# Feed-forward stages with seven block products per pair in place of eight

### What does this kernel compute?

```python
D_MODEL, SEQ, CTX_LEN, DEPTH, D_FF = 1024, 1024, 256, 2, 2816

def swiglu(h, w_in, w_out):
    gate, up = jnp.split(h @ w_in, 2, axis=-1)
    return (jax.nn.silu(gate) * up) @ w_out

for i in range(DEPTH):
    ...                       # mixer of the layer, added to x
    x_lat = x_lat + m_lat[5] * swiglu(modulate(rmsnorm(x_lat, norm2_g[i]), m_lat[3], m_lat[4]), ffn_w_in[i], ffn_w_out[i])
    if need_ctx:              # first layer alone
        x_ctx = x_ctx + m_ctx[5] * swiglu(modulate(rmsnorm(x_ctx, norm2_g[i]), m_ctx[3], m_ctx[4]), ffn_w_in[i], ffn_w_out[i])
```

### What was edited?

The first two pairs of each stage stay ordinary products. For the other twenty the product of a pair (256 rows of weights, 1024 features, the stage's tokens) is cut into 2x2 blocks: `a11`, `a12` (gate tile, first and second half of the features), `a21`, `a22` (up tile), and the activations into quarters by feature half and token half. Seven products of a half-length contraction on half the tokens, of sums of weight blocks and sums of quarters, give gate and up. VectorE forms four weight sums per pair, the low parts of seven 128x512 blocks, and adds up the seven results from four places in PSUM; ScalarE makes the high parts. The quarter sums `t1` to `t4` are made once per stage, in the room of x and h, during the ordinary pairs. x is therefore stored to memory by the stage before and read back, and the hidden tiles go through memory too: all output products now follow after all pairs, in the plain form of `product` in both layers. The modulation rows are summed in sixteen of the first stage's pairs, eight each. Some semaphores are released between stages. The diff, cut to its core:

```diff
+class Seven:
+    ORDER = ("b11", "t3", "t2", "t1", "b21", "t4", "b22")
+    BANK_OF = (0, 1, 2, 3, 0, 1, 3)
+    OPENS = (True, True, True, True, False, False, False)
+    def __init__(self, k, layer):
+        self.tokens = T if layer == 0 else LAT
+        self.half = h = self.tokens // 2
+        self.banks, self.cols = (1, h) if h <= BANK else (2, h // 2)
...
+        self.s_raw = [a11, a21, a11, self.s1[:, :], a12, a22, a12]
+    def pieces(self, k, j):
+        b = self.BANK_OF[j] * self.banks
+        return [(k.bank[:, b + n, 0:self.cols], n * self.cols) for n in range(self.banks)]
...
-def ffn(k, layer):
+def ffn_by_seven(k, layer):
...
         @block.sync
+            def load_a(s, n):
+                if n:
+                    e.wait_ge(s_lo_done, 7 * n + (0, -1)[s])
+                else:
+                    e.wait_ge(k.split_lo[s], s0)
+                e.dma_start(k.w[s][:, :], d["weights"][s0 + n, s]).then_inc(k.w_full[s], 16)
...
+            for n in range(LAST):
+                if spread_rows and n:
+                    for j in range(PER_PAIR * (n - 1) + 2, min(PER_PAIR * n + 2, ops)):
+                        load_row(j)
+                store(n, 0)
+                load_a(1, n + 2)
+                load_a(0, n + 2)
+                store(n, 1)
+            for g in range(2):
+                e.wait_ge(p_done, 7 * LAST + g + 1)
+                load_hid(g)
+            e.wait_ge(p_done, 7 * LAST + 4)
+            for part in range(3):
+                load_x(part)
...
         @block.tensor
+            def pair(n, first=False):
+                for j in range(7):
+                    e.wait_ge(s_lo_done, of(n, 7, j + 1))
...
+                    if j == 4:
+                        e.wait_ge(head, of(n, 1, 1))
+                    if j == 5:
+                        e.wait_ge(mix, of(n, 7, U7))
...
+                    if j == 6:
+                        e.wait_ge(mix, of(n, 7, C22))
...
+                    for kk in range(KH):
+                        if first and j in AT:
+                            e.wait_ge(t_lo_done, AT[j] + kk + 1)
+                        c1 = kk * P
+                        for p, (a, b) in enumerate(((f.s_hi[j], f.q_hi[j]), (f.s_lo[j], f.q_hi[j]), (f.s_hi[j], f.q_lo[j]))):
+                            for out, c in f.pieces(k, j):
+                                mm = e.matmul(out, a[:, c1:c1 + P], b[:, kk, c:c + f.cols], start=(opens and kk == 0 and p == 0),
+                                              stop=(kk == KH - 1 and p == 2), skip_group_check=not opens)
+                    mm.then_inc(p_done, 1)
+            plain_ahead()
+            plain_behind()
+            pair(0, True)
+            with e.Fori(0, LAST) as i:
+                pair((i, 1))
+            for g in range(GROUPS):
+                e.wait_ge(hid_lo_done, HG * (g + 1))
...
+                    product(k, e, m // half, k.acc[s], HG, rhs, N, at=m % half * P, stride=half * P).then_inc(k.acc_full[s], 1)
...
         @block.vector
+            def weights_lo(n, j):
+                e.wait_ge(s_hi_done, of(n, 7, j + 1))
+                e.tensor_tensor(f.s_lo[j][:, :], f.s_raw[j], f.s_hi[j][:, :].bitcast(F32), ALU.subtract).then_inc(s_lo_done, 1)
+            def outer_sums(n, first=False):
+                for s in range(2):
+                    e.wait_ge(k.w_full[s], of(n, 16, 16 * (s0 + 1)))
...
+                e.tensor_tensor(f.s1[:, :], f.a21, f.a22, ALU.add).then_inc(s_done, 1)
+                e.wait_ge(s_done, of(n, 4, 1))
+                e.tensor_tensor(f.a21, f.a11, f.a21, ALU.subtract).then_inc(s_done, 1)
...
+            def upper(n, first=False):
+                e.wait_ge(p_done, of(n, 7, 3))
+                e.wait_ge(head, of(n, 1, 1))
+                bank_sum(f.u, f.u, 2).then_inc(mix, 1)
+                e.wait_ge(mix, of(n, 7, U))
...
+                bank_sum(f.c22, f.u, 1).then_inc(mix, 1)
...
+            def body(n, following, first=False, two=None):
+                row = (lambda q: row_sum(two[0], two[1], q)) if two else (lambda q: None)
+                row(0)
+                row(1)
+                outer_sums(following)
+                weights_lo(following, 0)
+                weights_lo(following, 1)
+                inner_sum(following)
+                upper(n, first)
+                row(2)
+                row(3)
+                weights_lo(following, 2)
+                lower_right(n)
+                row(4)
+                row(5)
+                weights_lo(following, 3)
+                weights_lo(following, 4)
+                last_sum(following)
+                row(6)
+                row(7)
+                left_hidden(n, first)
+                weights_lo(following, 5)
+                upper_right(n)
+                weights_lo(following, 6)
+                right_hidden(n)
...
 def even_out(k):
+                    e.dma_start(d["x_mid"][:, i * 2 + s, :], k.x[:, i * 2 + s, :]).then_inc(k.x_stored, 16)
...
-        ffn(k, 0)
+        ffn_by_seven(k, 0)
         rg_lru(k)
-        ffn(k, 1)
+        ffn_by_seven(k, 1)
```

More of the change, by code:

```diff
@@ L208, in sem, with stage_sem, clear_past, release_past @@
         return self.ctx.enter_context(self.nc.semaphore(name))
+    def stage_sem(self, name):
+        made = self.nc.alloc_semaphore(name=name)
+        self.past.append(made)
+        return made
+    def clear_past(self, e):
+        for made in self.past:
+            e.sem_clear(made)
+    def release_past(self):
+        for made in self.past:
+            self.nc.release_semaphore(made)
+        self.past = []
 def load_pair(k, e, p):
@@ L261, in product @@
     return mm
[L264 to L285, removed]
 FIRST_ORDER = [(kk, s) for kk in range(KT - 2) for s in range(2)] + [(kk, s) for s in range(2) for kk in (KT - 2, KT - 1)]
@@ L2147, in ffn @@
[L2147 to L2154, removed]
+    f = Seven(k, layer)
@@ new lines, in ffn_by_seven @@
+    N, H, KH = f.tokens, f.half, f.kh
+    norm = Norm(k, 2 * layer + 1, rr_at=f.rr_at)
+    who = [(0, 0, LAT), (1, LAT, T)][:1 + (N > LAT)]
+    segments = lambda h: [(p, max(a, h * H), min(b, (h + 1) * H)) for p, a, b in who if a < (h + 1) * H and b > h * H]
+    PLAIN = 2
+    LAST = HT - PLAIN - 1
+    s0 = w0 + PLAIN
+    out_pair = w0 + HT
+    hid_pair = [k.at(f"hid_pair{layer}_{n}", H0 + n * KH * T, [P, 2, HG, T], F32R) for n in range(2)]
+    hid_hi, hid_lo = [pair[:, 0] for pair in hid_pair], [pair[:, 1] for pair in hid_pair]
@@ L2155, in ffn @@
+    hid_raw = [k.at(f"hid_raw{layer}_{n}", H0 + n * KH * T + HG * T, [P, HG, T]) for n in range(2)]
+    assert 2 * HG * T == KH * T
+    sq = k.at("sq_ffn", R0, [P, 2, T])
     rows = gate_rows(k, layer, 5)
     half = KT // 2
[L2157 to L2184, removed]
+    sem = lambda name: (k.sem if last else k.stage_sem)(f"f{layer}_{name}")
@@ new lines, in ffn_by_seven @@
+    s_done, s_hi_done, s_lo_done, p_done = sem("s_done"), sem("s_hi"), sem("s_lo"), sem("products")
+    old_scaled, step_back, columns = sem("old_scaled"), sem("step_back"), sem("columns")
+    scaled_done, b_hi_done, b_lo_done = sem("scaled"), sem("b_hi"), sem("b_lo")
+    plain_full, plain_free, plain_stored = [sem(f"plain_full{s}") for s in range(2)], [sem(f"plain_free{s}") for s in range(2)], sem("plain_stored")
+    b12_read, t_sum, t_hi_done, t_lo_done = sem("b12_read"), sem("t_sum"), sem("t_hi"), sem("t_lo")
@@ new lines, in ffn_by_seven @@
+    head, gate, mix = sem("head_copied"), sem("gate_silu"), sem("mixed")
+    hid_stored, hid_hi_done, hid_lo_done = sem("hid_stored"), sem("hid_hi"), sem("hid_lo")
+    hid_in, x_back = [sem(f"hid_in{n}") for n in range(2)], [sem(f"x_back{n}") for n in range(3)]
+    ends = sem("stored" if last else "cleared")
+    X_PARTS = ((0, 2), (2, KH), (KH, KT))
+    U, U7, C22, C21, HID1, C12, HID2 = range(1, 8)
+    T3, T2, T1, T4 = 1, 2, 3, 5
+    AT = {T3: 0, T2: KH, T1: 2 * KH, T4: 3 * KH}
+    step_bias = k.cc[:, 0:2 * KH].rearrange("p (w c) -> p w c", w=2)
@@ new lines, in load_x, with load_row @@
+            def load_x(part):
+                m0, m1 = X_PARTS[part]
+                e.dma_start(k.x[:, m0:m1, 0:N], d["x_mid"][:, m0:m1, 0:N]).then_inc(x_back[part], 16)
+            def load_row(j):
+                if j >= 2:
+                    e.wait_ge(late_used, used0 + j - 1)
+                e.dma_start(late[j % 2][:, :], d["ada_rows"][j if j < 2 * LATE else j - 2 * LATE]).then_inc(late_landed[j % 2], 16)
+            load_next(k, e, w0)
+            if spread_rows:
+                e.wait_ge(k.stat_full, norm.n + 1)
+                for j in range(2):
+                    load_row(j)
@@ new lines, in _ @@
+            for g in range(2):
[4 more added lines that the diff above has]
+                load_x(part)
+            for h in range(2):
+                store(LAST, h)
+            for g in range(GROUPS):
+                if g + 1 < GROUPS or not last:
+                    load_next(k, e, out_pair + g)
+                if g + 2 < GROUPS:
```

(256 more changed lines are left out.)

405 lines of the change are left out of this document (248 added, 157 removed).

### What does the profiler show before the change?

The page is one execution under the profiler, slowest core; times in us unless marked ns, Lnnn a source line. Parts: engine busy times, 40 slices in busy tenths (PEclk is TensorE's granted clock), DMA queues, the critical chain, the costliest instruction groups (busy, mean ns, idle before and its releaser), DMA issues. The chain is left out here.

```text
span 3293.9 us, 37847 instructions
## 1 busy us (share of the span) xinstructions
PE 3142.9 (95%) x14662; PEld 2506.0 (76%) x14662; DVE 1802.1 (55%) x2632; ACT 913.8 (28%) x1047; POOL 464.7 (14%) x426
## 2 busy tenths in 40 slices
PE   7999997999768999999999999999989999999999
PEld 6788854555656888888888887778768888888887
DVE  5767465675885344444444456677782433323333
ACT  4211144444112221111111112578752211111111
POOL 1000013777221100000000012000032000000000
PEclk7999997999889999999999999999999999999999
DMA  5454300003112112222222221211122111111112
GB/s 198 158 185 149 132 1 1 1 1 124 73 45 109 42 52 77 77 76 76 76 76 76 83 90 48 84 41 32 45 79 83 45 46 50 51 45 51 45 51 76
DMA packets 72620, 234.78 MB, mean 71 GB/s; under 512 B 9831, under 2 KB 19431, under 8 KB 70856
## 3 DMA queue, kind: packets, MB, share of 16 engines
q1 hardware_dynamic: 47784, 168.85, 14.8%
q0 software_dynamic: 14240, 50.94, 4.7%
q10 hardware_dynamic: 10496, 13.63, 1.2%
HBM read 207.70 MB, written 25.69 MB: 71 GB/s over the span
## 5 line engine op out<-in xcount | busy, mean ns | idle before, releaser
L259 PE MATMUL bank<-h_pair,w_hi 128*128 128x512 f32 (+1 forms) x2064 | 532.8, 383 | 0.9 <-ACT ss_first L2256 0.9
L245 DVE TENSOR_TENSOR w_lo<-w_raw,w_hi 128x1024 fp32r<-128x1024 f32 x191 | 238.4, 1249 | 419.5 <-ACT w_hi L239 418.7
L259 PEld LDWEIGHTS bank<-h_pair,w_hi 128*128 128x128 f32 x2064 | 377.3, 188 | 77.9 <-issue 1.3
L239 ACT ACTIVATE w_hi<-w_raw 128x1024 fp32r<-128x1024 f32 x191 | 200.8, 1052 | 642.1 <-PE bank L259 261.5
L275 PE MATMUL bank<-h_pair,w_hi 128*128 128x512 f32 x1344 | 366.8, 394 | 0.0
L2012 DVE SCALAR_TENSOR_TENSOR x<-bank,c_mods,x 128x1024 f32<-128x1024 f32 (+1 forms) x280 | 273.8, 1007 | 103.6 <-PE bank L259 100.5
L259 PE MATMUL bank<-h_pair,w_lo 128*128 128x512 f32 (+1 forms) x1032 | 305.1, 382 | 0.0
L275 PEld LDWEIGHTS bank<-h_pair,w_hi 128*128 128x128 f32 x1344 | 227.9, 188 | 43.4
L259 PEld LDWEIGHTS bank<-h_pair,w_lo 128*128 128x128 f32 x1032 | 189.0, 188 | 38.3
L275 PE MATMUL bank<-h_pair,w_lo 128*128 128x512 f32 x672 | 208.3, 391 | 0.0
L275 PE MATMUL bank<-hid_pair,w_hi 128*128 128x512 f32 x704 | 193.0, 395 | 0.0
(11 more groups left out here) (434 smaller groups left out, 5447.9 us busy)
## 6 DMA issues: line engine op xcount, KB each, us to landing
w_raw<-in_weights SPq DMA_DIRECT2D x194, 512.0 KB, 3.3
ada_rows<-in_ada_rows POOLq DMA_DIRECT2D x86, 256.0 KB, 3.8
ada_early<-in_ada_early SPq DMA_DIRECT2D x48, 256.0 KB, 3.1
c_rows<-in_ada_rows POOLq DMA_DIRECT2D x42, 256.0 KB, 3.9
ada_w<-in_ada_w SPq DMA_DIRECT2D x16, 512.0 KB, 16.9
u_scratch<-uc POOLq DMA_DIRECT2D x12, 640.0 KB, 3.5
spec_lat<-f_spec ACTq DMA_DIRECT2D x4, 1792.0 KB, 7.2
h_spec<-spec_lat SPq DMA_DIRECT2D x2, 3584.0 KB, 12.9
```

Source lines behind the costliest of these rows:

```text
L239: e.activation(k.w_hi[s][:, :], k.w[s][:, :], ACT.Copy).then_inc(k.split_hi[s], 1)
L245: e.tensor_tensor(k.w_lo[s][:, :], k.w[s][:, :], k.w_hi[s][:, :].bitcast(F32), ALU.subtract).then_inc(k.split_lo[s], 1)
L259: mm = e.matmul(out[:, c:c + m], w[:, c1:c1 + P], x[:, c:c + m], start=(first and kk == 0 and n == 0), stop=(last and kk == kt - 1 and n = ...
```

### What were the times without the change?

| | |
|---|---|
| time, median of 3 (lowest, highest) | 3295.48 us (3294.86, 3296.53) |
| span of the profiled execution | 3293.9 us |
| TensorE busy | 3142.9 us (95%) |
| TensorE weight loads busy | 2506.0 us (76%) |
| VectorE busy | 1802.1 us (55%) |
| ScalarE busy | 913.8 us (28%) |
| DMA | 234.78 MB, mean 71 GB/s |

### Faster or slower?

Faster: a run takes 3.0% less time than it did.

The kernel takes 3198.09 us (median of 4, 3197.89 to 3200.67) against 3296.01 us for the kernel before on the same chip: a ratio of 0.9701, 95% interval 0.9687 to 0.9715. It is 98 us faster.

The account below looks back on a forecast made before the run. The prediction took TensorE's columns and instructions to bound both feed-forward stages: 3295.5 - 54 (second stage) - 50 (first stage) + 7 (output products, plain pairs) + 16 (once-per-stage costs) = about 3215 us, range 3188 to 3248.

Parts of the forecast that it names:

- The main cause: Both feed-forward stages: TensorE sets the time, only columns and instructions count; twenty of 22 pairs go from eight products to seven.
- The second stage: Second feed-forward stage: a pair falls from 96 instructions of 512 columns to 84, 21.8 to 19.0 us; 54 us won.
- The term of the first stage: First feed-forward stage: 168 instructions of 320 columns at 0.15 us, a pair 25.2 us after 27.7; 50 us won.
- The strongest case against it: First-stage block products: 0.19 us weight load paces every 320-column instruction, 84 us lost, about 3349 us; chance of slower 0.09.
- Some 8 us once per stage: Each stage: extra operations ahead of the norm, first block pair's waits, turn to outputs with hidden tiles and x read back.
- 7 for the output products and the ordinary pairs: First stage: output products lose the joined form, 176 steps x 0.03 us, plain pairs some 2 us; 7 us back.
- No wait in the steady state: Block pairs: buffers leave most products a distance of several, so no wait is expected in the steady state.
- The forecast route: First block pair of each stage: waits for its sums and the second weight load, within some 8 us per stage.
- VectorE's slack: First-stage pairs with eight row sums: VectorE busy some 19 us of a 25 us pair, 0.685 us per 512 columns.

### Why was the prediction nearly right, and where it missed?

**The main cause was right: seven products for eight, at TensorE's price.** The prediction said that TensorE, without gaps in both feed-forward stages before, would go on without gaps and gain the columns that twenty pairs per stage no longer stream. The kernel went from 3296 to 3198 us. With an eighth product put back into every pair and all else as in the changed kernel, it took 3321 us, and the stretches of the block pairs grew by 70.4 us in the first stage and 51.6 in the second, where columns and instructions at their measured distance give 70.4 and 54.4. Moving x and the hidden tiles through memory, putting the outputs last and forming sums on VectorE brought nothing of the gain; without the trade of seven products for eight they make the kernel 0.7% slower than before. By the distance between starts the products won 59.8 us in the first stage and 54.4 in the second. Of these 114 us, 15 and 7 were lost again in the two stages, and 5 came from a stop of the old kernel that is gone: about 97, against 97.3 in the two stages' stretches.

**The second stage was sized right.** Forecast: 54 us won by the products and 8 lost once, 46 net. Measured: 54.4 won and 6.8 lost, 47.6 net, and 6.1 of the 6.8 are the two waits in the first block pair. A pair is 84 instructions at 0.227 us instead of 96.

**The term of the first stage was mis-sized: 59.8 us of products, not 50.** The prediction put an instruction of 320 columns at 0.15 us, between 0.13 for one of 256 and 0.227 for one of 512. It takes 0.1467. The step that failed was to lean on the 256-column instruction: 0.0033 us too much on each of 3360 instructions is 11 us. Between 320 and 512 columns the price rises by 0.080 us for 192 columns, 0.417 ns each, which is one column per cycle at 2.4 GHz with the granted clock at 1.00, and leaves 0.013 us on top of either; by that line 256 columns would cost 0.120. They cost 0.133 ((1.76 - 6 x 0.2267) / 3), and 160 columns cost 0.112 where the line says 0.080. So the price leaves the line below 320 columns, and 320 lies clear of that.

**The strongest case against it, a weight load of 0.19 us pacing every instruction of 320 columns, did not occur.** The load's record is still 0.188 us long, but the loads overlap each other: starts are 0.1467 us apart in the changed kernel, and 0.112 apart with each of these instructions cut into two of 160 columns. The trace of the kernel before shows it already, in a run of forty products of 128 columns, each with its own load:

```profile
2064.41 4.66 PEld L329 LDWEIGHTS bank<-c_ident,c_ones 128*128 128x128 f32 x40
2064.63 4.63 PE L329 MATMUL bank<-c_ident,c_ones 128*128 128x128 f32 x40
```

Forty loads of 0.19 us stand in 4.66 us, and the products start 0.112 us apart, the same distance as with 160 columns. So there is a floor of 0.112 us, and 0.19 us was never the pace. The Trainium skill (TensorE: Matmul & The Clock Gate, section LDWEIGHTS (loading the stationary operand)) gives a load as its columns divided by 1.2 in ns, from which 107 ns for 128 columns is an estimate. The floor of 112 ns agrees with that within 5% where the granted clock is 1.00; the 188 ns of the record are then the length of a load and not the distance between two. At the lower clock it does not agree: there the instructions of 160 columns started 213 ns apart, so the floor goes with TensorE's clock. That the load is what sets the floor is an inference; no run changed the loads alone.

**"Some 8 us once per stage" was about right in both stages; what the sum left out was a loss of the old kernel that fell away.** The second stage lost 6.8 us. For the first the forecast had 15: 7 for the output products and the ordinary pairs, and 8 once. It lost 15.1: 4.0 up to the first block product (2.6 of them the wait for it), 1.6 to a lower clock behind that wait, 1.7 in sixteen short products for the modulation rows that the old kernel had ahead of the stage, and 7.8 in the output products (plain steps of 1.76 us for 1.73, and a wait of 1.8 at the last group). But the old stage stood 3.3 us near its end, and its clock was at the lower level for some 3 us after that (0.57 granted from 2056 to 2060 us):

```profile
2056.04 0.73 PE L271 MATMUL bank<-hid_pair,w_hi 128*128 128x512 f32 x1 [3.31 <-DVE x L2012]
```

The two steps there took 5.50 and 3.12 us instead of 1.73, 5.2 us that the changed kernel no longer pays and that the forecast did not count. So the first stage's net gain is 49.7 us where the forecast had 35. Of the 17 us by which 3215 was too slow, some 10 are the price of 320 columns, 5 this stop, and most of the rest the second stage. That the 8 us fit is partly luck: the lower clock and the sixteen products were not among the causes named for them, and reading the hidden tiles and x back, which was, shows no wait of TensorE at the turn to the output products.

**"No wait in the steady state" was right; the first block pair was the exception, as forecast, but by a second route as well.** The forecast route is the second weight load. Here is the second stage's first block pair, VectorE's and TensorE's rows in the timelines:

```profile
2579.70 0.69 DVE L2654 TENSOR_TENSOR s_raw<-w_raw 128x512 f32<-128x512 f32 x1 [4.90 <-DMA w_raw<-in_weights]
...
2583.80 0.69 DVE L2669 TENSOR_TENSOR c<-u,bank 128x512 f32<-128x512 f32 x1
...
2584.59 0.47 PE L2397 MATMUL bank<-t_hi,slot_hi 128*128 128x512 f32 x1 [2.67 <-issue]
```

VectorE waits until 2579.70 us for the next pair's weights, does their sums and low parts, and only then reads the bank (2583.80 to 2584.49) that the sixth product needs; TensorE starts it at 2584.59 after 2.7 us. In the later pairs of the stage VectorE still waits for the weights, 3.8 to 4.5 us each time, but they land some 7 us into the pair and not 11.6, and the bank is read before TensorE needs it. The other route goes through ScalarE. In the first stage, ahead of the first block product:

```profile
1190.60 3.03 DVE L2642 TENSOR_TENSOR t_lo<-t_raw,t_hi 128x640 fp32r<-128x640 f32 x4
...
1194.27 0.69 DVE L2656 TENSOR_TENSOR w_raw<-w_raw,w_raw 128x512 f32<-128x512 f32 x1
1194.99 0.63 ACT L2467 ACTIVATE slot_hi<-w_raw 128x512 fp32r<-128x512 f32 x1 [11.76 <-DVE w_raw L2656]
1196.98 0.63 ACT L2467 ACTIVATE slot_hi<-w_raw 128x512 fp32r<-128x512 f32 x1 [1.36 <-DVE w_raw L2661]
1197.52 5.11 ACT L2455 ACTIVATE t_hi<-t_raw 128x640 fp32r<-128x640 f32 x8
1202.54 1.22 ACT L2445 ACTIVATE sg_whole<-bank 128x1280 f32<-128x1280 f32 x1
...
1203.90 0.54 PE L2397 MATMUL bank<-b_hi,slot_hi 128*128 128x320 f32 x2 [2.62 <-ACT sg_whole L2445]
```

ScalarE stood 11.76 us, waiting for a weight sum of VectorE (done at 1194.96), with another weight block, eight high parts and the gate of the last ordinary pair behind it in its program; the gate frees the banks that the first block product writes. The Trainium skill (the same page, section Architectural detail: the array is 16× 32×32, not 1× 128×128) calls ScalarE's and VectorE's queues strictly first in, first out; the rows agree. Most of the 11.76 us is not the sums: until 1193.54 us VectorE made quarter sums and their low parts, which stand ahead of the weight sums in its program. With the weight sums left out ScalarE still stood there, twice:

```profile
1187.32 0.63 ACT L2467 ACTIVATE slot_hi<-w_raw 128x512 fp32r<-128x512 f32 x1 [4.44 <-DVEq L2654]
1193.95 0.63 ACT L2467 ACTIVATE slot_hi<-w_raw 128x512 fp32r<-128x512 f32 x1 [6.00 <-DVEq L2659]
```

But the gate came 2.7 us earlier in the stage, and that was enough: TensorE's wait of 2.6 us in the first stage was gone, the one of 3.4 us in the second was down to 0.8, and the kernel took 3190.8 us. That is the price of the sums on VectorE: 7 us by the times and some 9 by the traces of both stages up to their output products, all around the first block pairs and none in the pairs after them.

**VectorE's slack was sized well.** Forecast: some 19 of 25 us busy in a pair with row sums. Measured: 17.7 of 24.6. With the low parts of the summed blocks computed twice, four more operations a pair and 103 us of VectorE's time, the two stages took 6.5 us longer, and the three waits that grew stand around the first block pair.

### What carries over to other kernels?

A block scheme with seven products pays where TensorE is the limit and the engines that form the sums fit beside it; price it by the distance between starts of instructions of the very width that it will use, since one of half the width can lie on a floor. A short run of narrow instructions elsewhere in the old trace can show that floor before anything is built. In a loop that runs ahead by one turn, look for the loss in the first turn: there the loads, the sums and the freeing of banks stand one behind another on engines that work in program order, and a long wait at the head of one engine holds up work of another kind behind it.

### What was not expected of the hardware?

The floor of 0.112 us for an instruction of 128 or 160 columns, each with its own weight load, is one, and that it is 0.213 us at the lower clock. The other is what a short gap can do to TensorE's clock. These are windows of the kernel after (columns as in the table by window above, the clock third from the right):

```profile
1204.00:1208.00 4.00, 4.00 (x17) 4.00 (x18) 3.90 (x6) 1.94 (x4) 0.00 (x0) 0.57 0.41 164
...
2568.00:2572.00 4.00, 3.93 (x17) 3.30 (x18) 3.90 (x6) 2.22 (x5) 0.00 (x0) 1.00 0.33 131
```

Ahead of the first block pair of the first stage TensorE stood 2.6 us, and for some 3 us afterwards two instructions of 320 columns started 0.53 us apart instead of 0.29, the lower of its two clock levels (1.2 GHz): 1.6 us more. Ahead of the second stage's it stood 3.4 us, and the clock stayed at 1.00. With the low parts computed twice, both gaps of the second stage were over 4 us, and each was followed by about 3 us at the lower level:

```profile
2571.40:2574.80 3.40, 3.40 (x8) 2.68 (x9) 3.26 (x5) 1.40 (x3) 0.00 (x0) 0.51 0.38 154
...
2592.00:2595.00 3.00, 3.00 (x8) 2.31 (x8) 2.96 (x5) 0.12 (x1) 0.00 (x0) 0.50 0.00 0
```

So of the 5.9 us that this kernel's second stage lost up to its outputs, 2.7 are longer waits and about 3.2 the clock after them. The length of the gap alone does not decide. The 2.6 us gap of the first stage was followed by the lower level with an eighth product and with the instructions of 160 columns too, but the 2.7 us gap in the second stage was not; the 3.4 us gap left the clock at 1.00 here and with an eighth product, and was followed by some 6 us at the lower level with the instructions of 160 columns. What does decide, the runs leave open.
